# Experts' short branch at 88 columns instead of 96

## The chip, the cores and the metric

The kernel runs on one core of one Trainium2 chip. The metric is the device time of one execution in microseconds (us), lower is better. All arithmetic is in 32-bit floats.

## The reference, cut to what matters

Two blocks run one after the other on 256 tokens of width 1024. Almost all of both is untouched here. The change concerns the last piece of the second block, a mixture of eight experts:

```python
logits = t @ w_router                      # (256, 8)
top_val, top_idx = lax.top_k(logits, 2)    # every token picks two experts
top_w = softmax(top_val)
for e in range(8):
    gate_e = sum(where(top_idx == e, top_w, 0), -1)
    out = out + gate_e[:, None] * swiglu(t, w13[e], w2[e])   # w13: 1024 x 5632, w2: 2816 x 1024
```

An expert's output counts only for the tokens that picked it. There are 512 picks, 64 for an expert on average. The reference's router, evaluated on its inputs, gives the eight experts 64, 73, 87, 64, 48, 55, 66 and 55 tokens.

## The kernel before

The kernel lists each expert's tokens on the chip and computes an expert for its list alone. One loop in each engine's program goes over the eight experts. TensorE (PE) reads the length of the list into a register (`many`) and takes one of two branches: a short one, in which the list is a block of `NARROW` columns, and a general one of 256 columns. The other engines (VectorE, ScalarE, the queue of SyncE that issues the weight loads) have one program for both branches.

```python
with pe.If(many <= NARROW):
    expert(e, NARROW)
with pe.Else():
    expert(e, S)          # S = 256
```

In one expert PE goes through four stages:

- **Gather** (L1312): eight tiles of the listed tokens' columns are collected into `h_t` by products with a selection matrix (16 products, each issued as two instructions, as every 32-bit product here is).
- **Up** (`up_rounds`, L1288): four rounds of eleven groups. A group is one tile of 128 outputs, eight products deep, in one of four PSUM banks. In the short branch a product's 128 output columns are computed as two halves of 64 that lie side by side in the array:

```python
columns = ((0, P // 2), (P // 2, P)) if width <= NARROW else ((0, P),)
...
    for lo, hi in columns:
        mm = pe.matmul(half(b)[lo:hi, 0:width], w[:, lo:hi], h[:, k, 0:width], ...)
```

  So a group is 8 x 2 halves x 2 = 32 instructions, a round 352, the stage 1,408. ScalarE (L1804) and VectorE (L3033) take each group out of its bank, always 256 columns of it.
- **Down** (L1331): 2 sides x 22 products of 512 columns; the list's `width` is here the number of columns of the stationary operand, not of the moving one.
- **Scatter** (L1347): the results go back to the tokens' places, 256 columns wide, with the list on the partitions.

Weights reach PE through `ring`, a buffer of three slots. A round of the up stage is three chunks (4, 4 and 3 groups: 2,048, 2,048 and 1,536 KB), the down stage six (2,048, 1,792 and 1,792 KB for each side). SyncE's queue issues the load of a chunk (L669 up, L678 down) when PE has finished the chunk that lies in its slot, so at most two loads are under way while PE works on the third slot, and what PE needs next must have landed by then. Loads run ahead across stages and experts by these three slots and no further.

Of the kernel before, what the change touches and what calls it, by code (L numbers as in the profile page):

```python
# [53 lines left out]
BANKS = 8  # L54
MIX = HG * HD // P
LIN = 4
NARROW = 96
TRIOS = ((0, 1, 2), (3, 4, 5), (6, 7, 2))
HALVES = ((0, P // 2), (P // 2, P))

# [328 lines left out]
def build(nc, dram, out, periods):  # L389
    plan = Plan()  # L390
    with ExitStack() as ctx:
# [311 lines left out]
        def _(pe):  # L703
# [569 lines left out]
            def up_rounds(p, gp, width):  # L1273

                lin = p.what
                columns = ((0, P // 2), (P // 2, P)) if width <= NARROW else ((0, P),)
                with pe.Fori(0, lin.rounds) as i:
# [74 lines left out]
            with pe.Fori(0, NE) as e:  # L1352
                many = pe.value_load(count[0:1, bass.ds(e, 1)], min_val=0, max_val=S)
# [3 lines that stand above are left out]
# [1919 lines left out]
```

## Time and profile before

| | |
|---|---|
| time, median of 3 runs | 3125.34 us (3122.75 to 3127.96) |
| span of the profiled execution, first to last instruction | 3115.5 us |
| median less span (what lies around the span, start and end) | 9.84 us |
| PE busy | 96% of the span |
| DMA moved | 733.16 MB, mean 235 GB/s |
| mean granted TensorE clock | 0.984 of 2.4 GHz |

Times of the trace count from the first instruction. The experts fill the stretch from 2239.7 to about 3095 us. The profile was taken of one execution; what it calls the span is what the sums below are made on, and the 9.84 us around it are carried unchanged.

### The profile page before, as it was taken

Reading aid. Unit: us, or ns where it says so; the run is one execution under the profiler, and the core shown is the slowest. Engines: PE = TensorE matmul, PEld = TensorE weight load, DVE = VectorE, ACT = ScalarE, POOL = GpSimd, SP = SyncE. Lnnn points to the kernel's source line nnn. Section 1 sums busy time; section 2 is a strip of 40 time slices with the busy share of each in tenths; the row PEclk is TensorE's granted clock in tenths of the full one; section 3 lists DMA queues with packets and bytes.
Section 4 is the critical chain, followed back from the end, with each engine's and each line's share of the span. In section 5 each row is a group of like instructions: output and inputs, shape, how many; then the busy total and the mean of one; then the engine's idle time right before and its main releaser. Section 6 shows DMA issues by size and latency. Waiting matters only on the chain.

```text
span 3115.5 us, 67965 instructions
## 1 busy us (share of the span) xinstructions
PE 2981.2 (96%) x28542; PEld 2638.7 (85%) x28543; DVE 1597.4 (51%) x3029; ACT 600.1 (19%) x1423; POOL 15.6 (1%) x27
## 2 busy tenths in 40 slices
PE   5999999999999999999999899996998999999999
PEld 4999888899999988889988689986878668866875
DVE  6776762476677666247666558897411121111212
ACT  1112114111111211311112311144201101110111
POOL 0000000000000000000000000000000000000000
PEclk8999999999999999999999999997999999999999
DMA  8665663455466565345655257802397888889885
GB/s 310 244 257 199 249 240 145 151 201 220 174 248 259 217 246 221 142 162 190 233 209 234 99 218 302 324 38 111 116 357 287 308 341 334 316 309 354 330 313 206
DMA packets 55543, 733.16 MB, mean 235 GB/s; under 512 B 6609, under 2 KB 6793, under 8 KB 10805
## 3 DMA queue, kind: packets, MB, share of 16 engines
q1 hardware_dynamic: 51364, 716.68, 59.6%
q0 software_dynamic: 3984, 13.74, 1.3%
q8 instruction: 140, 2.29, 0.3%
q14 instruction: 55, 0.44, 0.0%
HBM read 729.31 MB, written 4.23 MB: 235 GB/s over the span
## 4 chain that ended last, share of the span: by engine, by line
PE 84%; DMA 9%; DVE 5%; issue 1%; ACT 1%; SPq 0%; DVEq 0%; ACTq 0%
PE psum L729 35%; PE psum L818 18%; PE psum L1288 11%; PE psum L1331 10%; DMA ring<-in_up_e_dram 3%; PE psum L805 3%; PE psum L723 2%; DMA ring<-in_up_dram 1%; DMA ring<-in_down_e_dram 1%; DMA ring<-in_w_ccch_dram 1%; PE psum L1312 1%; PE psum L1347 1%; DVE ring L1838 1%; DVE work L1824 1%; DMA ring<-in_ada_dram 1%
## 5 line engine op out<-in xcount | busy, mean ns | idle before, releaser
L1288 PE MATMUL psum<-h_t,ring 128*64 128x96 f32 x11264 | 470.9, 246 | 7.1 <-DMA ring<-in_up_e_dram 6.9
L1288 PEld LDWEIGHTS psum<-h_t,ring 128*64 128x64 f32 x11264 | 466.7, 137 | 10.5 <-issue 9.5
L729 PE MATMUL psum<-work,ring 128*128 128x128 f32 x3680 | 440.8, 275 | 2.2 <-ACT work L1420 2.2
L729 PEld LDWEIGHTS psum<-work,ring 128*128 128x128 f32 x3680 | 425.2, 192 | 3.1 <-issue 1.6
L729 PE MATMUL psum<-work 128*128 128x128 f32 x3328 | 388.8, 275 | 1.5 <-issue 1.0
L729 PEld LDWEIGHTS psum<-work 128*128 128x128 f32 x3328 | 380.0, 192 | 1.9 <-issue 1.1
L1838 DVE SCALAR_TENSOR_TENSOR ring<-ring,cond 128x1024 f32<-128x1024 f32 x240 | 279.3, 1219 | 88.4 <-DMA ring<-in_ada_dram 88.3
L1331 PE MATMUL psum<-ring,work 128*96 128x512 f32 x704 | 304.1, 593 | 0.8 <-DMA ring<-in_down_e_dram 0.6
L818 PE MATMUL psum<-work,ring 128*128 128x256 f32 x1344 | 294.3, 381 | 2.5 <-DMA ring<-in_m_out_dram 1.3
L818 PE MATMUL psum<-h_t,ring 128*128 128x256 f32 x1344 | 294.1, 381 | 1.0 <-ACT h_t L1541 1.0
L818 PEld LDWEIGHTS psum<-work,ring 128*128 128x128 f32 x1344 | 256.3, 191 | 39.0 <-DMA ring<-in_m_out_dram 1.7
L818 PEld LDWEIGHTS psum<-h_t,ring 128*128 128x128 f32 x1344 | 255.2, 191 | 38.4 <-issue 2.8
L729 PE MATMUL psum<-h_t,ring 128*128 128x128 f32 x2272 | 268.4, 277 | 11.7 <-DMA ring<-in_m_xm_dram 7.9
L3033 DVE TENSOR_TENSOR work<-work,psum 128x256 f32 x176 | 74.1, 421 | 398.8 <-PE psum L1288 398.8
L729 PEld LDWEIGHTS psum<-h_t,ring 128*128 128x128 f32 x2272 | 261.7, 193 | 14.8 <-DMA ring<-in_m_xm_dram 8.1
L1331 PEld LDWEIGHTS psum<-ring,work 128*96 128x96 f32 x704 | 114.1, 163 | 185.3 <-issue 182.9
L1931 DVE TENSOR_TENSOR work<-ring 128x1024 f32<-128x1024 f32 (+1 forms) x93 | 120.1, 1291 | 142.7 <-DMA ring<-in_up_dram 74.6
L3039 DVE COPY work<-psum 128x512 f32<-128x512 f32 x16 | 11.1, 691 | 283.3 <-PE psum L1331 283.3
L729 PE MATMUL psum<-h_t,work 128*128 128x128 f32 x1136 | 138.4, 275 | 0.0
L729 PEld LDWEIGHTS psum<-h_t,work 128*128 128x128 f32 x1136 | 132.6, 192 | 0.0
L805 PE MATMUL psum<-work,ring 128*128 128x257 f32 x448 | 103.4, 389 | 30.3 <-DVE work L2175 26.5
L805 PEld LDWEIGHTS psum<-work,ring 128*128 128x128 f32 x448 | 86.8, 195 | 44.9 <-issue 31.7
(378 smaller groups left out, 2547.5 us busy)
## 6 DMA issues: line engine op xcount, KB each, us to landing
ring<-in_up_e_dram SPq DMA_DIRECT2D x64, 2048.0 KB, 7.7
ring<-in_ada_dram SPq DMA_DIRECT2D x60, 2048.0 KB, 8.5
ring<-in_up_dram SPq DMA_DIRECT2D x55, 2048.0 KB, 8.3
ring<-in_down_e_dram SPq DMA_DIRECT2D x32, 1792.0 KB, 8.8
ring<-in_down_dram SPq DMA_DIRECT2D x20, 2816.0 KB, 10.5
ring<-in_up_e_dram SPq DMA_DIRECT2D x32, 1536.0 KB, 8.3
ring<-in_down_e_dram SPq DMA_DIRECT2D x16, 2048.0 KB, 8.8
ring<-in_w_qk_dram SPq DMA_DIRECT2D x12, 2048.0 KB, 8.1
```

The lines of the kernel that those rows point to most:

```text
L723: mm = pe.matmul(half(bank_of), right(i), left(0, i), start=(first and i == 0), stop=(i == lin.depth - 1), skip_group_check=not first)
L729: mm = pe.matmul(bank(bank_of)[:, pair * P:(pair + 1) * P], w, right(i), start=(first and pair == 0 and i == 0), stop=(pair == lin.pairs - ...
L805: mm = pe.matmul(psum[:, b * 512:b * 512 + S + 1], ring[:, slot, (m * DT + k) * P:(m * DT + k + 1) * P], raw[:, k, :], start=(k == 0), sto ...
L818: mm = pe.matmul(half(b), w, moving(k, j * lin.groups + m), start=(k == 0), stop=(k == depth - 1))
L1288: mm = pe.matmul(half(b)[lo:hi, 0:width], w[:, lo:hi], h[:, k, 0:width], start=(k == 0), stop=(k == lin.depth - 1))
L1312: mm = pe.matmul(half(b)[:, 0:width], h_tok[:, t, f * P:(f + 1) * P], sel[:, t, 0:width], start=(t == 0), stop=(t == TT - 1))
L1331: mm = pe.matmul(bank(2 * side + n)[0:slots(n), :], mid[:, k, n * P:n * P + slots(n)], ring[:, slot, (k - first) * 512:(k - first + 1) * 512],
L1347: mm = pe.matmul(half(b), y_pos[0:slots(n), n, f * P:(f + 1) * P], gate_sel[0:slots(n), n, :], start=(n == 0), stop=(n == lists - 1))
L1824: dve.tensor_tensor(o, a, b, op).then_inc(dve_done, steps.one())
L1838: e = dve.scalar_tensor_tensor(w, w, 1.0, cond[:, :], ALU.mult, ALU.mult, accum_out=col)
L1931: dve.tensor_tensor(s1, a21, a22, ALU.add).then_inc(signal["weight_sums"], 1)
L3033: dve.tensor_tensor(o, o, half(b), ALU.mult).then_inc(bank_free[b], 1)
```

## The change

The constant goes from 96 to 88. It sets the condition of the branch, the condition for the two halves, and the width of the short branch. PE's instructions stay in their number and order, and those of all other engines are the same.

```diff
-NARROW = 96
+NARROW = 88
```

On PE, at the start of the up stage's first round (`h_t` is the gathered list, `ring` the weights; each row reads output<-inputs, stationary columns x moving columns, count):

```order
-L1288 MATMUL psum<-h_t,ring 64x96 x8
+L1288 MATMUL psum<-h_t,ring 64x88 x8
 L1285 REGISTER_ALU
-L1288 MATMUL psum<-h_t,ring 64x96 x2
+L1288 MATMUL psum<-h_t,ring 64x88 x2
```

Only the moving width is another. In the down stage, also on PE, it is the stationary operand that becomes narrower and the 512 moving columns stay:

```order
-L1331 MATMUL psum<-ring,work 96x512 x8
-L708 ISA
-L1331 MATMUL psum<-ring,work 96x512 x7
+L1331 MATMUL psum<-ring,work 88x512 x8
+L708 ISA
+L1331 MATMUL psum<-ring,work 88x512 x7
```

Nothing moved here either; the wait for the next weights (L708) stands where it stood.

## Rows read from the trace of the kernel before

**Rows 1.** The page: shares of the chain that ended last, by line.

```profile
PE psum L729 35%; PE psum L818 18%; PE psum L1288 11%; PE psum L1331 10%; DMA ring<-in_up_e_dram 3%; PE psum L805 3%; PE psum L723 2%; DMA ring<-in_up_dram 1%; DMA ring<-in_down_e_dram 1%; DMA ring<-in_w_ccch_dram 1%; PE psum L1312 1%; PE psum L1347 1%; DVE ring L1838 1%; DVE work L1824 1%; DMA ring<-in_ada_dram 1%
```

**Rows 2.** Groups by line and shape, 2240 to 3115 us: busy us, mean ns, idle before.

```profile
L1288 PE MATMUL psum<-h_t,ring 128*64 128x96 f32 x11264 | 470.9, 246 | 7.1 <-DMA ring<-in_up_e_dram 6.9
...
L1331 PE MATMUL psum<-ring,work 128*96 128x512 f32 x704 | 304.1, 593 | 0.8 <-DMA ring<-in_down_e_dram 0.6
L1331 PEld LDWEIGHTS psum<-ring,work 128*96 128x96 f32 x704 | 114.1, 163 | 185.3 <-issue 182.9 <-DMA ring<-in_down_e_dram 2.0
L3033 DVE TENSOR_TENSOR work<-work,psum 128x256 f32 x176 | 74.1, 421 | 398.8 <-PE psum L1288 398.8
L1804 ACT ACTIVATE work<-psum 128x256 f32 x176 | 65.8, 383 | 131.7 <-PE psum L1288 131.5
```

**Rows 3.** PE's timeline, fourth expert: start us, us, instructions, [idle before <-releaser].

```profile
2566.98 3.71 PE L1312 MATMUL psum<-work 128*128 128x96 f32 x32
2570.62 29.35 PE L1288 MATMUL psum<-h_t,ring 128*64 128x96 f32 x704
2600.57 14.74 PE L1288 MATMUL psum<-h_t,ring 128*64 128x96 f32 x352 [0.60 <-DMA ring<-in_up_e_dram]
2615.62 15.05 PE L1288 MATMUL psum<-h_t,ring 128*64 128x96 f32 x352 [0.31 <-DMA ring<-in_up_e_dram]
2630.59 38.01 PE L1331 MATMUL psum<-ring,work 128*96 128x512 f32 x88
2668.44 3.62 PE L1347 MATMUL psum<-work 96*128 96x256 f32 x16
```

**Rows 4.** PE's timeline: third and fifth expert, last two rounds of the up stage.

```profile
2494.54 14.74 PE L1288 MATMUL psum<-h_t,ring 128*64 128x96 f32 x352 [0.47 <-DMA ring<-in_up_e_dram]
2509.78 14.74 PE L1288 MATMUL psum<-h_t,ring 128*64 128x96 f32 x352 [0.50 <-DMA ring<-in_up_e_dram]
...
2706.41 14.74 PE L1288 MATMUL psum<-h_t,ring 128*64 128x96 f32 x352 [0.46 <-DMA ring<-in_up_e_dram]
2721.64 14.97 PE L1288 MATMUL psum<-h_t,ring 128*64 128x96 f32 x352 [0.48 <-DMA ring<-in_up_e_dram]
```

**Rows 5.** Windows: us, busy of PE, PEld, DVE, ACT, POOL; clock, DMA share, GB/s.

```profile
2119.90:2123.70 3.80, 3.73 (x128) 3.58 (x124) 3.73 (x7) 0.00 (x0) 0.00 (x0) 1.00 0.01 4
2352.00:2359.00 7.00, 6.68 (x34) 6.69 (x34) 1.96 (x4) 1.37 (x4) 0.00 (x0) 0.54 0.00 0
2475.00:2480.00 5.00, 5.00 (x126) 4.98 (x122) 0.00 (x0) 1.53 (x4) 0.00 (x0) 1.00 1.03 406
2490.00:2525.00 35.00, 33.88 (x804) 33.29 (x801) 9.16 (x22) 1.53 (x4) 0.00 (x0) 1.00 0.98 384
```

**Rows 6.** The chain that ended last, fourth expert's up stage: start us, us, what.

```profile
2570.69 20.05 PE psum L1288 x480
...
2590.97 9.31 DMA ring<-in_up_e_dram
...
2600.57 5.51 PE psum L1288 x128
...
2606.31 9.01 DMA ring<-in_up_e_dram
```

**Rows 7.** The page: loads of 2,048 KB of the experts' weights, median us to landing.

```profile
ring<-in_up_e_dram SPq DMA_DIRECT2D x64, 2048.0 KB, 7.7
...
ring<-in_down_e_dram SPq DMA_DIRECT2D x16, 2048.0 KB, 8.8
```

**Rows 8.** PE's timeline: an earlier product in two halves of 64 columns.

```profile
2119.71 3.91 PE L1198 MATMUL psum<-work,ring 128*64 128x64 f32 x128
```

**Rows 9.** The page: products 256 columns wide.

```profile
L818 PE MATMUL psum<-work,ring 128*128 128x256 f32 x1344 | 294.3, 381 | 2.5 <-DMA ring<-in_m_out_dram 1.3
```

**Rows 10.** PE's timeline: the start of the second expert, behind a long idle.

```profile
2352.32 0.69 PE L1305 MATMUL psum<-ident,work 128*128 128x128 f32 x2 [7.19 <-issue]
2352.80 6.40 PE L1312 MATMUL psum<-work 128*128 128x96 f32 x32
```

## The prediction

> **What bounds the kernel now.** I first read the chain that ended last [rows 1]. The experts' up products (L1288) are 11% of it and their loads (`in_up_e_dram`) stand there as DMA with 3%. A PE-bound stage whose chain still runs through its own weight loads is one to look at closely, since the change makes only PE's part shorter. Next come the groups by line and shape for the experts' stretch [rows 2]: the 11,264 up instructions are exactly 8 experts x 1,408, all 96 columns wide, so all eight lists took the short branch. PE waited 6.9 us in all for up weights. VectorE and ScalarE take 421 and 383 ns for a group and spend most of the time waiting for PE, so they bound nothing.
>
> PE's timeline of the fourth expert [rows 3] gives the pace. The 704 instructions of two rounds take 29.35 us; without the tail of the last (246 ns by its mean) that is 29.1 / 703 = 41.4 ns from start to start, 352 x 41.4 = 14.57 us a round. A round's weights are 5,632 KB or 5.767 MB, so in its up stage PE eats 396 GB/s. After the second round the timeline shows a wait for a load, and one round later another: the starts behind them are 2600.57 and 2615.62, 15.05 us apart. In the third and the fifth expert the same two waits are 15.24 and 15.23 us apart [rows 4]. Both ends of these rounds are landings, so 15.17 us, their mean, is the loads' own pace (380 GB/s), already 0.6 us more than PE needs. The windows agree [rows 5]: from 2490 to 2525 us the DMA engines are 98% busy at 384 GB/s, and 406 GB/s is a good five microseconds.
>
> So the up stage starts with three slots full, PE eats them faster than they are filled, and from about its middle the loads set the pace. The down stage is different: 38.01 us for the same kind of ring, PE-paced.
>
> **The change, part by part.** *Up products.* Two halves of 64 moving columns stand elsewhere in this trace: 128 instructions in 3.91 us at full clock [rows 5, 8], or with some 0.2 us of tail taken off, 29 ns apart. From 64 to 96 columns the spacing grows by 41.4 - 29.1 = 12.3 ns, 0.385 ns a column; eight columns are worth 3.1 ns by that slope and 41.4 x 8/96 = 3.45 ns if all of the spacing is columns. I take 3.2. Nothing that I see sets a floor between: 29 ns is reached with the same kind of weight loads. The new spacing is 38.2 ns, the round 13.45 us, the stage 4.5 us shorter if PE alone decided, 36 us over eight experts (38.9 us by the upper value).
>
> *But* a round in 13.45 us asks for 5.767 / 13.45 = 429 GB/s, and no stretch of [rows 5] gives that. What remains is bounded from both sides on the chain of the fourth expert [rows 6]: 480 products, a load of 9.31 us that was issued when the slot came free, 128 products, a load of 9.01 us, and then PE again.
>
> Upper bound: the loads keep these durations and everything PE does between them shrinks. That is 480 x 3.2 = 1.54 us before the first, 128 x 3.2 = 0.41 before the second. Behind the second, the stage now ends 2630.59 - 2615.62 = 14.97 us later [rows 3]. Then the first weights of the down stage come in the way: they are issued when the slot of the first chunk is free (5.51 - 0.41 = 5.10 us, and the 0.23 us from there to the issue that the chain has between 2606.08 and 2606.31), take 8.8 us [rows 7], and PE starts 0.29 us behind a landing (2600.57 against 2600.28), together 14.4, a gain of 0.55 where PE alone would gain 1.5. Sum 2.5 us an expert, 20 us in all.
>
> Lower bound: the loads hold their pace of 15.17 us a round, so that only the first issue of a stage comes earlier, by the 0.41 us that its first chunk takes less; then PE simply waits longer. 8 x 0.41 = 3.3 us.
>
> Between these I take the middle, 11 us. The 9.0 and 9.3 us on the chain are 1.3 to 1.6 above the 7.7 us median of such loads [rows 7]: they stand in a queue, so an earlier issue mostly means a longer wait, which is the lower bound's case. Against that, the engines do reach 406 GB/s [rows 5], at which two rounds would take 2 x (15.17 - 14.2) = 1.9 us less, the upper bound's size.
>
> By the Trainium skill, "DMA: Bandwidth & Descriptors" (section "Where 436 GB/s comes from"), loads from HBM are bound at about 358 GB/s a core when both cores of a pair stream, and one long load of a single core reached 425. The first figure would make a round 16.1 us, and the change worth nothing; the second 13.6, and almost all of PE's gain would come through. This trace, of one core, lies between them with 15.17 us, and the measurement decides.
>
> *Costed at nothing.* Gather (L1312): 32 instructions in 3.71 us are 111 ns apart [rows 3], far over two 96-column halves, so columns don't set them; if they did, 8/96 of 8 x 3.71 us would be 2.5 us. Down: its 512 moving columns stay, 38.01 / 88 = 432 ns; the narrower stationary operand loads in 163 ns beneath a 593 ns product [rows 2], and uncovered it would be 704 x 163 x 8/96 = 9.6 us at most. Scatter: 3.62 / 16 = 226 ns with 96 partitions against 294.3 / 1344 = 219 with 128 [rows 3, 9], so partitions don't count. VectorE and ScalarE work on 256 columns as before; a group now comes every 32 x 38.2 = 1,222 ns, more than the 421 + 383 ns that both take for it even one behind the other [rows 2]. The branch: the longest list has 87 tokens, so all eight stay short. No wait is added; each existing wait for a chunk (in the up stage and at the head of the down stage) has only PE's own next products behind it.
>
> **Sum.** 3115.5 - 11 = 3104.5 us of span; with the 9.84 us that the median lies above the span, 3114 us. What is late next is the first weights of the down stage.
>
> **The rivals.** *Full pace of PE.* The loads follow because they are asked earlier. All of PE's 36 us and the 6.9 us of waits [rows 2] would go: 3082 us, or anything from there to 3105. For it: the best window. Against it: 429 GB/s is wanted in every round. This is what the page's 425 GB/s would give; the trace's rounds don't bear it out.
>
> *The loads hold their pace*, and PE's saved time comes back as waits of 1.6 us more a round: a gain of up to 6 us, 3119 to 3125. For it: 98% DMA share, and three experts with rounds within 0.2 us of one another [rows 4, 5]. Against it: first rounds run at PE's pace now and have some room.
>
> *Slower: the clock.* Longer waits could cost PE its full clock. Behind an idle of 7.19 us the gather ran 6.40 us instead of 3.71 [rows 3, 10], in a window of clock 0.54 [rows 5], nearly all of it at the lower of the two levels (1.2 of 2.4 GHz): 2.7 us lost. If the two waits of each up stage did that, 16 x 2.7 - 11 = 32 us would be lost: 3157 us. It decides from the fifth such wait on (11 / 2.7 = 4.1). Against it: today's waits of 0.3 to 0.6 us leave 1.00 in the window [rows 3 to 5], and the new ones should be 1 to 2.5 us.
>
> *The branch.* Had one list over 88 tokens, that expert would run 704 instructions of 256 columns at 219 ns [rows 9], 154 us instead of 58.3, and the down stage twice (38.01 more): 134 us more, 3250 us. The rows only show lists of at most 96; that 87 fits is from the reference's router, so this is left a very small chance.
>
> **How the numbers follow.** Forecast, 3105 to 3119: 0.71. Full pace: 0.07. Loads hold their pace: 0.18. Clock 0.03, branch 0.01. What this kernel's measurement can tell from no change is about 0.2%, 6.25 us: below 3119 is faster (0.71 + 0.07 = 0.78), the third case is the same (0.18), the last two slower (0.04). The range from 3099 to 3121 holds the forecast, the slow end of the full pace (0.03) and some of the third case (0.06).
>
> **What would show it.** Right: the up instructions 38.2 ns apart within a chunk; PE's waits for up and down weights at some 35 us together (8 x (58.6 - 53.8)); waits of one to two and a half microseconds ahead of the third and fourth round and about one ahead of the down stage; rounds between waits of 14.2 to 15.2 us; up stages of about 58.6 us instead of 59.97; all else as before. Wrong: spacing still above 40 ns (then columns don't set it), up stages near 54 us with few waits (full pace), a clock under 1.00 in up windows, or instructions of 256 columns in the gather.

## The result, and the profile after

| | before | after |
|---|---|---|
| median, first timing | 3124.82 us (4 runs) | 3096.39 us (3094.87 to 3109.71, 4 runs) |
| ratio, 95% interval | | 0.9917 [0.9899, 0.9935] |
| span of the profiled execution | 3115.5 us | 3093.2 us |
| up stage, mean of eight (first up product to first down product) | 59.82 us | 56.98 us |
| PE's waits for up weights | 6.9 us in 12 | 14.2 us in 20 |

The change makes the kernel faster by 28 us in this timing, and by 19 us in a second one (below). The forecast was a gain of 11 us, 3114; 3096 lies 3 us below the range of 3099 to 3121. The spans differ by 22.3 us and the eight up stages by 8 x (59.82 - 56.98) = 22.7 us, so the up stage is where it comes from. The 9.84 us that the sums carried unchanged did not stay: after, the median lies 3.2 us above the span. Executions that have both on record last 2.1 to 2.3 us longer than their own span, so the profiled execution before was some 7 us faster than its median, and the medians differ by more than the spans. These are the groups of the experts' stretch after, as [rows 2] has them of before (busy us, mean ns | idle before and what ended it):

```profile
L1288 PE MATMUL psum<-h_t,ring 128*64 128x88 f32 x11264 | 438.6, 240 | 14.8 <-DMA ring<-in_up_e_dram 14.2 <-issue 0.5
...
L1331 PE MATMUL psum<-ring,work 128*88 128x512 f32 x704 | 304.0, 593 | 2.6 <-DMA ring<-in_down_e_dram 2.5
L1331 PEld LDWEIGHTS psum<-ring,work 128*88 128x88 f32 x704 | 109.9, 157 | 191.1 <-issue 187.3 <-DMA ring<-in_down_e_dram 3.6
L3033 DVE TENSOR_TENSOR work<-work,psum 128x256 f32 x176 | 74.1, 421 | 374.3 <-PE psum L1288 374.3
L1804 ACT ACTIVATE work<-psum 128x256 f32 x176 | 65.8, 383 | 116.4 <-PE psum L1288 116.2
```

All eight lists still take the short branch (11,264 instructions, now of 88 columns). The up products are busy 32 us less, the down stage's 704 as long as before, and the waits for up weights have doubled, by 7 us. Twice 6.9 is far from the 35 us of waits that the prediction expected.

PE's timeline of the fourth expert is the counterpart of [rows 3]:

```profile
2561.38 3.70 PE L1312 MATMUL psum<-work 128*128 128x88 f32 x32
2565.01 32.09 PE L1288 MATMUL psum<-h_t,ring 128*64 128x88 f32 x832
2597.55 8.71 PE L1288 MATMUL psum<-h_t,ring 128*64 128x88 f32 x224 [0.45 <-DMA ring<-in_up_e_dram]
2606.75 13.57 PE L1288 MATMUL psum<-h_t,ring 128*64 128x88 f32 x352 [0.48 <-DMA ring<-in_up_e_dram]
2620.58 4.95 PE L1331 MATMUL psum<-ring,work 128*88 128x512 f32 x11 [0.26 <-DMA ring<-in_down_e_dram]
```

The stage lasts 55.57 us instead of 59.97, and the first wait comes 128 instructions later than before. From the wait at 2606.75 to the head of the down stage the last round takes 13.83 us, where before it took 14.97. The fourth expert has the shortest last round of the eight after the change, so the means of all eight say more (a round lasts from its first up product to that of the next, the last one to the first down product):

| mean of eight experts, us | round 1 | round 2 | round 3 | round 4 |
|---|---|---|---|---|
| before | 14.66 | 14.89 | 15.38 | 14.89 |
| after | 13.84 | 13.90 | 14.68 | 14.55 |
| the change again (below) | 13.92 | 13.84 | 14.67 | 14.49 |

The first two rounds together are 1.8 us shorter and the last two did not become longer in return: they are 1.0 us shorter, 14.6 us each where 15.17 us was taken for the loads' pace. The chain through the fourth expert's stage, as in [rows 6]:

```profile
2565.08 32.03 PE psum L1288 x832
...
2597.34 9.12 DMA ring<-in_up_e_dram
...
2606.75 5.09 PE psum L1288 x128
...
2612.01 8.52 DMA ring<-in_down_e_dram
```

A load still takes some 9 us from issue to landing (9.31 and 9.01 before), and what shrank is PE's piece ahead of it. The loads moved more bytes a second, from DMA engines that had been 97% busy before. These are windows of the fourth expert, before and then after (the last three columns are clock, DMA share, GB/s):

```profile
2580.00:2630.00 50.00, 49.00 (x1175) 48.48 (x1173) 8.85 (x21) 7.31 (x17) 0.00 (x0) 1.00 0.97 381
...
2574.00:2621.00 47.00, 45.80 (x1179) 44.95 (x1175) 9.37 (x23) 7.18 (x17) 0.00 (x0) 1.00 1.00 408
```

### The profile page after: what moved, and what is told of

It reads as the page before. It is cut to its first block, busy times and chain, and to the rows that moved or that the text cites. A ratio compares the mean times of both kernels' runs of the same rounds, so it can differ in the third digit from the quotient of the medians.

```text
span 3093.2 us, 67965 instructions
## 1 busy us (share of the span) xinstructions
PE 2949.1 (95%) x28542; PEld 2600.0 (84%) x28543; DVE 1597.9 (52%) x3029; ACT 600.4 (19%) x1423; POOL 15.6 (1%) x27
## 4 chain that ended last, share of the span: by engine, by line
PE 83%; DMA 10%; DVE 5%; issue 1%; ACT 1%; SPq 0%; DVEq 0%; ACTq 0%
PE psum L729 35%; PE psum L818 18%; PE psum L1331 10%; PE psum L1288 9%; DMA ring<-in_up_e_dram 3%; PE psum L805 3%; DMA ring<-in_down_e_dram 2%; PE psum L723 2%; DMA ring<-in_up_dram 1%; DMA ring<-in_w_ccch_dram 1%; PE psum L1312 1%; PE psum L1347 1%; DVE work L1824 1%; DVE ring L1838 1%; DMA ring<-in_ada_dram 1%
## 5 line engine op out<-in xcount | busy, mean ns | idle before, releaser
L1288 PE MATMUL psum<-h_t,ring 128*64 128x88 f32 x11264 | 438.6, 240 | 14.8 <-DMA ring<-in_up_e_dram 14.2
L1288 PEld LDWEIGHTS psum<-h_t,ring 128*64 128x64 f32 x11264 | 432.1, 137 | 20.6 <-issue 18.8
L1331 PE MATMUL psum<-ring,work 128*88 128x512 f32 x704 | 304.0, 593 | 2.6 <-DMA ring<-in_down_e_dram 2.5
L818 PEld LDWEIGHTS psum<-h_t,ring 128*128 128x128 f32 x1344 | 255.2, 191 | 38.4 <-issue 2.8
L1331 PEld LDWEIGHTS psum<-ring,work 128*88 128x88 f32 x704 | 109.9, 157 | 191.1 <-issue 187.3
## 6 DMA issues: line engine op xcount, KB each, us to landing
ring<-in_down_dram SPq DMA_DIRECT2D x20, 2816.0 KB, 10.6
```

Of the source, the lines that this page charges most:

```text
L818: mm = pe.matmul(half(b), w, moving(k, j * lin.groups + m), start=(k == 0), stop=(k == depth - 1))
L1331: mm = pe.matmul(bank(2 * side + n)[0:slots(n), :], mid[:, k, n * P:n * P + slots(n)], ring[:, slot, (k - first) * 512:(k - first + 1) * 512],
```

## The experiments

Two theories stood against each other at first. R: the loads follow PE's requests. C: the loads have a ceiling near what the rounds show. Ratios are to the kernel before, timed beside each.

| run | median us | ratio, 95% interval | mean up stage us |
|---|---|---|---|
| the change again | 3103.96 | 0.9939 [0.992, 0.9958] | 56.92 |
| only up at 88 | 3099.26 | 0.9929 [0.9914, 0.9943] | 56.73 |
| all but up at 88 | 3123.03 | 1.001 [0.9997, 1.0022] | 60.09 |
| chunks of 3, 4, 4 | 3109.15 | 0.9953 [0.9939, 0.9968] | 58.26 |
| 80 columns | 3089.10 | 0.9881 [0.9848, 0.9914] | 56.15 |
| 64 columns | 3067.07 | 0.9825 [0.9791, 0.9859] | 52.94 |
| quarter loads, 96 | 3110.63 | 0.9954 [0.9942, 0.9967] | 58.45 |
| quarter loads, 88 | 3077.49 | 0.9844 [0.9811, 0.9876] | 54.30 |
| early halves, 88 | 3079.23 | 0.9855 [0.9833, 0.9877] | 54.48 |
| halves, not early, 88 | 3101.66 | 0.9925 [0.9903, 0.9946] | 57.79 |
| early halves, 96 | 3115.42 | 0.9968 [0.9954, 0.9983] | 58.81 |
| branch at 80 | 3238.74 | 1.0362 [1.0335, 1.0388] | 56.59 (seven short lists) |

**The change again.** No edit.

> The changed kernel timed again, in more rounds. Theory R (requests): a load lands some 9 us after its issue whatever PE does, and its issue follows PE's finishing of a chunk, so a faster PE also gets its loads sooner; up stages stay near the 57 us of the first profile of the changed kernel and the gain is 20 to 28 us. Theory C (ceiling): the loads have a pace of their own and the first profile caught a lucky stretch; then up stages scatter between 55 and 59 us from profile to profile and the gain comes out nearer to 11 us.

The up stages repeat within 0.1 us in the mean, which speaks against a lucky stretch. The gain is 19 us here against 28 before, the intervals overlap, and a part of the spread between executions can be seen in this profile: PE's timeline at the start of the second and the third expert.

```profile
2349.19 0.69 PE L1305 MATMUL psum<-ident,work 128*128 128x128 f32 x2 [5.98 <-issue]
2349.67 6.97 PE L1312 MATMUL psum<-work 128*128 128x88 f32 x32
...
2463.79 0.69 PE L1305 MATMUL psum<-ident,work 128*128 128x128 f32 x2 [7.84 <-issue]
2464.27 6.97 PE L1312 MATMUL psum<-work 128*128 128x88 f32 x32
```

The idle of [rows 10] occurs twice here and once in each of the first two profiles. Each one costs its own 6 to 8 us and, with the gather behind it at 6.97 instead of 3.70 us, some 10 us; in the profiles of the changed kernel the up round behind it is another 0.9 to 2.0 us longer. It falls together with loads of instructions: in the kernel before, three packets of 16 KB on the instruction queue lie in it, the last until 2352.40 us, where PE starts at 2352.32. This is the queue's line from 2345.5 to 2352.5 us (packets, MB, share of the engines' time):

```profile
q8 instruction: 3, 0.05, 3.7%
```

From 2353 to 3100 us there is none, and no such idle. In the profile here three more packets lie in the idle before the third expert, where the first two profiles have neither. None of the runs varied this, so it is not shown that PE waits for these loads; the kernel before has the idle as well, and it is no part of the change.

**Only the up products, and all but them.** `width` of `up_rounds` in the short branch apart from that of the rest:

```diff
-                up_rounds(place("upE", e), place("gather", e), width)
+                up_rounds(place("upE", e), place("gather", e), min(width, 88) if width < S else S)
...
-                    expert(e, NARROW)
+                    expert(e, 96)
```

and, for the other run, `96 if width < S else S` in the first and the second left at 88, with the halves chosen by `width < S`.

> One part of the change alone: the up products take 88 columns, gather and down stay at 96 (the eight columns between are not computed, no list reaches them). If the up stage carries all of the gain, this is within 2 us of the whole change (some 20 to 28 us under the kernel before). If the narrower gather or the narrower stationary operand of the down stage count, it lies above the whole change by up to 2.5 us for the gather and 9.6 us for the down stage.

> The rest of the change alone: gather and down at 88 columns, the branch at 88, the up products at 96. If the up stage carries the gain, the time is that of the kernel before within 3 us and up stages last 59 to 60 us as before. If the rest counts, up to 12 us less.

The up products alone give what the whole change gives, within the spread of its two timings, and the rest alone gives a ratio of 1.001. The costs set to nothing were nothing that can be seen: after the change the gather takes 3.70 us where it took 3.71, the down stage 38.00 where it took 38.01, and the scatter stage 3.62 as before.

**Chunks of 3, 4 and 4 groups.**

```diff
-        "upE": Rounds(4, (4, 4, 3), DT, "up_e"), ...
+        "upE": Rounds(4, (3, 4, 4), DT, "up_e"), ...
```

> The changed kernel with a round's chunks of 3, 4 and 4 groups instead of 4, 4 and 3: same work and bytes, but the first slot of each round comes free after 96 instructions instead of 128, 1.2 us earlier. Both theories say that an earlier first issue helps where the loads decide: theory C 1.2 us an expert, once (8 to 10 us in all, since a ceiling is not lifted by it); theory R more, since each round's chain through PE and the first chunk's load becomes shorter by 1.2 us for PE and by about 1.2 for the smaller load: two to three us an expert, 16 to 24 us in all, until PE itself (53.7 us an up stage) is the bound. A gain of nothing would mean that the last chunk of a round, now larger, is what is waited for.

Neither theory's expectation held: up stages are 1.3 us longer than the changed kernel's, and PE waited 21.6 us for up weights instead of 14.2:

```profile
PE psum L1288 <- DMA ring<-in_up_e_dram: 21.6, 22, 2.1
```

The expectation was badly reasoned. A load is asked for when the old chunk of its slot is done and needed when PE has gone once around the ring. With 4, 4, 3 there are 7, 7 and 8 groups of PE's work between, with 3, 4, 4 it is 8, 7 and 7: the same row, rotated. So there was nothing to gain inside a stage. Why the stages became longer was not tried further and stays open. Whether the kernel is slower by it the times don't settle: the interval overlaps that of the changed kernel's second timing and not that of the first.

**Narrower still.** `expert(e, 80)` and `expert(e, 64)` in the branch for lists of at most 88:

```diff
-                    expert(e, NARROW)
+                    expert(e, 64)
```

> The short branch eight columns narrower still: 80 columns for lists of at most 88 (tokens from the 81st of a list on are left out). PE's spacing should be 35 ns (38.2 less 3.2), a round 12.3 us, and PE alone would need 49.3 us for an up stage. Theory R (a load lands about 9 us after an issue that follows PE): the chain through PE's first chunk and a load shrinks again, up stages of about 54.5 us, 20 us less than the changed kernel. Theory C (the loads have a pace of their own, by the changed kernel's profiles near 14.5 us a round): only the first issue comes 0.4 us earlier and the first rounds reach the loads' pace sooner, up stages of 56 us or more, at most 8 us less than the changed kernel.

> 64 columns (tokens from the 65th of a list on are left out): spacing 29 ns, a round 10.2 us, PE alone 41 us an up stage, so the loads decide from the first round on and their own pace is measured. Theory R: 9 us a load behind PE's 3.7 us and some 0.7 us between make rounds of 13.4 us and up stages of about 51.5 us, some 44 us under the changed kernel. Theory C: rounds stay at 14.4 to 15.2 us, up stages of 54 to 56 us, 8 to 24 us under the changed kernel.

80 columns do not decide: up stages of 56.15 us are what C said, and the time is 7 us under the change's first timing, as C said, but 15 us under its second, nearer to R's 20. At 64 columns PE is far ahead of the loads and waits for nearly every chunk; the timeline of the third expert:

```profile
2466.64 3.95 PE L1288 MATMUL psum<-h_t,ring 128*64 128x64 f32 x128 [1.38 <-DMA ring<-in_up_e_dram]
...
2480.11 12.03 PE L1288 MATMUL psum<-h_t,ring 128*64 128x64 f32 x352 [1.97 <-DMA ring<-in_up_e_dram]
2493.61 3.95 PE L1288 MATMUL psum<-h_t,ring 128*64 128x64 f32 x128 [1.46 <-DMA ring<-in_up_e_dram]
...
2506.84 5.36 PE L1331 MATMUL psum<-ring,work 128*64 128x512 f32 x12 [1.73 <-DMA ring<-in_down_e_dram]
```

Rounds of 13.47 and 13.50 us, 5.767 / 13.5 = 427 GB/s; the window over this stretch says 430 at a DMA share of 1.01:

```profile
2466.00:2507.00 41.00, 33.60 (x1057) 33.01 (x1058) 10.54 (x27) 5.33 (x12) 0.00 (x0) 0.96 1.01 430
```

The issues and landings in the trace show the loads' pace without PE's starts: in these rounds loads of 2,048 KB land 4.89 us apart and those of 1,536 KB 3.69 to 3.71, whenever they were asked for, as from a queue that is served without a gap. So C falls, with its rounds of 14.4 to 15.2 us. The most that loads sustained here is 427 to 430 GB/s, and the 380 GB/s of the kernel before were no ceiling, with the DMA share at 0.97 to 0.98 all the same.

**PE's own pace.** The up loads cut to the first quarter of each chunk, at 96 and at 88 columns:

```diff
-                        sp.dma_start(ring[:, slot, 0:hi - lo], src[:, lo:hi])...
+                        sp.dma_start(ring[:, slot, 0:(hi - lo) // 4], src[:, lo:lo + (hi - lo) // 4])...
```

> The kernel before with up loads that bring only the first quarter of each chunk (the rest is computed from what lies in the slot): no load is waited for, so this measures PE's own pace at 96 columns. By both theories up stages of 1408 x 41.4 ns = 58.3 us and no waits for up weights, 8 x (59.8 - 58.3) = 12 us under the kernel before.

> The same at 88 columns: PE's own pace, 1408 x 38.2 = 53.8 us an up stage, 36 us under the run at 96 columns with quarter loads if the predicted spacing is right (31 us under 37.7 would mean it is not). It is what the change would be worth if the loads never decided.

PE's timeline of the fourth expert, first at 96, then at 88 columns:

```profile
2568.67 58.51 PE L1288 MATMUL psum<-h_t,ring 128*64 128x96 f32 x1408
2627.11 38.01 PE L1331 MATMUL psum<-ring,work 128*96 128x512 f32 x88
```

```profile
2564.00 54.06 PE L1288 MATMUL psum<-h_t,ring 128*64 128x88 f32 x1408
2617.99 38.00 PE L1331 MATMUL psum<-ring,work 128*88 128x512 f32 x88
```

Without a wait the stage lasts 58.44 and 53.99 us: 4.45 an expert, 35.6 us in all where 36 were predicted. The spacing, (54.06 - 0.24) / 1407 = 38.25 ns, was predicted as 38.2. The medians are 33 us apart. (The means of the eight, 58.45 and 54.30 us, hold starts of a stage behind the long idle.)

**Asked for earlier.** Each up chunk is loaded in two parts, called halves: the weights of its first two groups and the rest. The second waits for the whole old chunk as before; the first only for the second group of it (`lin.at[c][1]`), except in the first round, whose slots held the down stage's weights. PE waits for both halves.

```diff
+                        if early:
+                            _, b, n, _ = lin.at[c][1]
+                            sp.wait_ge(bank_full[b], products(p, b, n, i, lin.per_full[b]))
+                        else:
+                            sp.wait_ge(chunk_done[slot], use + 1)
+                        sp.dma_start(ring[:, slot, 0:cut], src[:, lo:lo + cut]).then_inc(half_in[slot], 16)
+                        if early:
+                            sp.wait_ge(chunk_done[slot], use + 1)
+                        sp.dma_start(ring[:, slot, cut:hi - lo], src[:, lo + cut:hi]).then_inc(chunk_in[slot], 16)
...
+                        pe.wait_ge(half_in[slot], (p.of("of " + lin.source, 0, i, 1) + 1) * 16)
```

> The changed kernel with each up chunk loaded as two halves, the first two groups' weights and the rest, and the first half asked for as soon as PE is through the second group of the slot's old chunk, some 2.4 us sooner than before; same bytes, same work of PE. Theory R (what holds the loads below the 427 GB/s that they showed at 64 columns is that they are asked for late): waits for up weights nearly go, up stages of 54 to 55 us instead of 57, 16 to 24 us under the changed kernel. Rival D (the loads are slower because PE, ScalarE and VectorE use the memory beside them more densely, or because of where the data lies): up stages stay at 56.5 to 57 us, no gain.

> Control: the same two halves, both asked for only when PE is through the whole old chunk. By theory R no gain from the cut alone: the changed kernel's time within 5 us, up stages of 56.5 to 57.5 us. If the cut into 1 MB loads itself helps or hurts, it shows here.

> The early halves with the kernel before, at 96 columns. Theory R: the waits go, up stages at PE's own 58.45 us instead of 59.8, 8 to 11 us under the kernel before; the early halves at 88 and 96 columns are then 8 x 4.48 = 36 us apart, what the change is worth without the loads. Rival D: no gain over the kernel before.

The fourth expert with early halves at 88 columns (the up line is L1303 in this kernel; the view begins at 2555 us and so leaves out the stage's first 8 instructions, from 2554.45 us on):

```profile
2554.80 54.05 PE L1303 MATMUL psum<-h_t,ring 128*64 128x88 f32 x1400
2608.78 38.00 PE L1346 MATMUL psum<-ring,work 128*88 128x512 f32 x88
```

No wait for a load is left, here or in the other seven experts: the up stage, 54.33 us, is at PE's own pace but for 0.3 us, with every byte loaded. The rival D, that something beside PE or the place of the data slows the loads, would have left it at 57 us. PE's wait for up weights with halves that are not asked for early (in total, times, longest):

```profile
PE psum L1303 <- DMA ring<-in_up_e_dram: 18.3, 26, 1.5
```

The cut alone gives nothing over the changed kernel (up stages of 57.79 us, a ratio of 0.9925); the earlier request gives it all. At 96 columns the early halves gain 10.6 us, and at 88 columns 46.8 us over the kernel before, so between the two the change is worth 3115.42 - 3079.23 = 36.2 us, what PE's own pace gives (35.6). The early halves at 88 columns beat both kernels.

**The branch at 80.** `NARROW = 80`.

> The same change made once more, 80 instead of 88, nothing left out: the list of 87 tokens no longer fits and takes the general branch, the other seven take 80 columns. Both theories: the third expert's up stage 704 x 219 ns = 154 us and its down stage 76 us, some 134 us more than a short one, so about 3089 + 134 = 3220 us, 3% slower than the kernel before; its up stage would wait for no load.

One expert, the third, takes the general branch, as the list of 87 tokens must:

```profile
2466.40 152.11 PE L1288 MATMUL psum<-h_t,ring 128*128 128x256 f32 x704
2618.34 75.70 PE L1331 MATMUL psum<-ring,work 128*128 128x512 f32 x176
```

152 us and 76 us, against 154 and 76 expected. The run is 3238.74 - 3089.10 = 150 us over 80 columns for all, and the spans of the two profiles differ by 138 us. The expected 134 left out the gather and the scatter of 256 columns, 7.07 us each instead of 3.7 and 3.6; the rest is not broken down.

## Why the prediction was wrong

**The size of one term.** The direction, the place and PE's part were right. What failed is the step "Both ends of these rounds are landings, so 15.17 us, their mean, is the loads' own pace", and with it the lower bound of 3.3 us and the middle of 11 us between the two bounds. Between those two landings lies PE's first chunk: the next load into its slot is issued only when PE is through it. 5.51 us of PE, 0.23 to the issue, 9.01 for the load and 0.30 to PE are the 15.05 us between the fourth expert's waits, and [rows 6] showed all of them. The pace that the loads showed when PE was ahead of them is 13.5 us a round. The lower bound let PE give back in longer waits all that it saved but the 0.41 us of one chunk; in the means of eight experts 1.8 us came from the first two rounds, 0.7 from the third and 0.3 from the last, 2.8 us an expert. The reason for keeping near the lower bound, "an earlier issue mostly means a longer wait", did not hold either: in the last two rounds a load took 8.9 us from issue to landing before and 9.1 after (means of eight experts). The upper bound, which let the load keep its duration and PE's pieces shrink, has 1.54, 0.41 and 0.55 for the same three, 20 us in all; the profiles have 22.7. The second timing's 3104 us lies inside the range, but its up stages of 56.9 us and its 16.3 us of waits are those of the first profile, so the step failed there too.

**Why 88 columns wait and 96 hardly did.** A chunk of four groups is asked for seven groups before it is needed. Seven groups of 32 instructions last 224 x 41.4 ns = 9.27 us at 96 columns and 8.57 at 88. In the last two rounds the loads took about 9 us at either width, with half a microsecond more for the issue and the start of PE. Before, that was the brink; after, the last two rounds come out short, with waits of up to 1.4 us. (The first load that is issued in a stage takes 7.4 to 7.5 us, and the first two rounds mostly ran at PE's pace.) At 64 columns the seven groups last 224 x 29 ns = 6.5 us and PE waits for nearly every chunk. That this slack decides is shown by the early halves, at both widths. How a later request makes the loads slower is not shown: a load is under way all the time in the kernel before as well, and a load asked for 2.65 us before the one ahead of it landed came 6.65 us behind that one there (fourth expert), where one asked for 2.57 us before came 4.89 us behind at 64 columns (third expert).

**Waits of 35 us.** Expected from the same term; 16.7 us were measured (14.2 for up, 2.5 for down weights). The product written beside the 35, 8 x (58.6 - 53.8), is 38.4. The head of the down stage did become a place of waiting, 0.26 to 0.75 us in five of eight experts, less than the one microsecond expected.

**Rounds of 14.2 to 15.2 us between waits.** Of the sixteen third and fourth rounds after the change ten lie inside, four below (13.58 to 14.05) and two above (15.43 and 15.55); the mean is 14.6. This sign held in the main, and it could not tell the bounds apart: the prediction's error was to take next to nothing from the first two rounds in its lower bound.

**The spacing, 38.2 ns,** held (38.25), and the 4.5 us an expert too (4.45). **The terms at nothing** held, with the rest of the change at a ratio of 1.001 [0.9997, 1.0022].

**The rivals.** Full pace of PE was given 0.07. It did not happen with the change alone, where some 63% of PE's 4.5 us came through (2.84), and it did with the early halves. Its stated reason, that loads follow because they are asked earlier, carried the part that came through. That loads hold their pace did not come about. The clock was no price of the new waits: the windows of the up stages that are shown have 1.00. It was below that once, at the start of the second expert's up stage, behind the long idle and not behind a wait for weights, and that round lasted 15.51 us where others lasted 13.50:

```profile
2358.00:2360.00 2.00, 2.00 (x32) 2.00 (x30) 0.04 (x1) 0.00 (x0) 0.00 (x0) 0.50 0.00 0
```

The branch behaved much as costed, on the kernel that has it at 80.

**The Trainium skill's figures.** Of the two in the Trainium skill, "DMA: Bandwidth & Descriptors" (section "Where 436 GB/s comes from", with the note on single cores and pairs under "Measured" ahead of it), the 425 GB/s of one long load on a single core agrees with the 427 to 430 measured at 64 columns. The 358 GB/s of a streaming pair does not bind this program on one core: its loads ran at 380 GB/s before and at up to 430.

## What to carry to other kernels

Where a ring of buffers feeds PE, count how much of PE's work lies between the request for a chunk and its use, and compare that with the time from issue to landing; a round between two waits is no measure of the loads as long as the next request hangs on PE's work in it. A DMA share near 1 does not say that the loads are at their ceiling: 0.97 to 0.98 went with 381 to 384 GB/s here and 1.01 with 430. When PE is made faster, the cheap follow-up is to ask for the next weights sooner, by part of a slot if need be.

## What the runs showed of the hardware

At 64 columns PE lost half its clock behind a wait of 1.97 us and did not behind one of 2.56 us. Windows of the third expert, behind the first, and of the sixth, behind the second:

```profile
2480.00:2482.00 2.00, 1.89 (x41) 1.92 (x43) 0.05 (x1) 0.00 (x0) 0.00 (x0) 0.63 1.03 442
2482.00:2484.00 2.00, 2.00 (x44) 2.00 (x43) 0.71 (x2) 0.00 (x0) 0.00 (x0) 0.52 0.98 418
2484.00:2486.00 2.00, 2.00 (x76) 2.00 (x73) 0.73 (x3) 0.00 (x0) 0.00 (x0) 1.00 0.96 406
...
2775.00:2779.00 4.00, 3.81 (x128) 3.84 (x128) 1.26 (x3) 0.00 (x0) 0.00 (x0) 1.00 1.00 425
```

0.52 is close to the lower of the two levels, 1.2 GHz. The 352 instructions behind that wait took 12.03 us instead of the 10.48 of the stage's first round, and no time was lost that can be seen: PE waited for the next load all the same, and the round lasted 13.50 us like its neighbour's 13.47. What of the work before the two waits made the difference no run shows.
